# Rope weights beside the other latent weights: two products a contraction tile instead of three

**Trace summary.** The page is one execution under the profiler, slowest core; times in us unless marked ns, Lnnn a source line. Parts: engine busy times, 40 slices in busy tenths (PEclk is TensorE's granted clock), DMA queues, the critical chain, the costliest instruction groups (busy, mean ns, idle before and its releaser), DMA issues. The chain is left out here.

```text
span 1476.8 us, 24138 instructions
## 1 busy us (share of the span) xinstructions
PE 1217.0 (82%) x8148; PEld 843.0 (57%) x8148; DVE 674.9 (46%) x1859; ACT 430.6 (29%) x981; POOL 228.2 (15%) x366
## 2 busy tenths in 40 slices
PE   7887888997994998778679699999989499887770
PEld 5776677775773554444355566777567455444430
DVE  5455664444663452222263356555665435322226
ACT  3555664344310211110121144444530121111111
POOL 1111012222012222221210000000001223212113
PEclk9989999999995999998879799999989599989995
DMA  5221123411629999999650120000041999999975
GB/s 174 72 67 61 30 95 104 161 59 48 247 97 372 374 361 365 390 374 396 269 208 1 61 102 16 15 30 15 2 162 47 388 356 368 354 374 386 394 289 192
DMA packets 61413, 290.80 MB, mean 197 GB/s; under 512 B 12720, under 2 KB 23152, under 8 KB 44288
## 3 DMA queue, kind: packets, MB, share of 16 engines
q1 hardware_dynamic: 49440, 265.90, 48.7%
q0 software_dynamic: 10560, 18.90, 4.0%
q10 hardware_dynamic: 1312, 4.72, 0.8%
HBM read 275.91 MB, written 29.29 MB: 207 GB/s over the span
## 5 line engine op out<-in xcount | busy, mean ns | idle before, releaser
L1758 PE MATMUL psum<-w_gu,moe_xgT 128*64 128x256 f32 x1968 | 263.3, 413 | 66.7 <-DMA w_gu<-in_w_gate_up 54.2
L1758 PEld LDWEIGHTS psum<-w_gu,moe_xgT 128*64 128x64 f32 x1968 | 154.6, 147 | 159.1 <-issue 113.9
L199 PE MATMUL psum<-x_hi,ab_w_hi 128*128 128x288 f32 x384 | 127.3, 332 | 7.3 <-ACT ab_k_tok L725 4.7
L1806 ACT ACTIVATE moe_silu<-psum 64x256 f32<-64x256 f32 x64 | 24.1, 377 | 336.8 <-PE psum L1758 292.1
L1831 DVE COPY moe_xgT<-psum 128x512 f32<-128x512 f32 x64 | 44.3, 692 | 167.6 <-PE psum L1748 166.8
L200 PE MATMUL psum<-x_lo,ab_w_hi 128*128 128x288 f32 x384 | 116.8, 304 | 0.0
L201 PE MATMUL psum<-x_hi,ab_w_lo 128*128 128x288 f32 x384 | 116.5, 303 | 0.0
L1705 POOL DMA_INDIRECT y_d<-mix,moe_slots x60 | 55.5, 925 | 361.5 <-DVE mix L1844 355.4
L1775 PE MATMUL psum<-w_dn,moe_hidT 128*64 128x512 f32 x352 | 85.1, 604 | 2.2 <-issue 2.2
L199 PEld LDWEIGHTS psum<-x_hi,ab_w_hi 128*128 128x128 f32 x384 | 75.9, 198 | 13.7 <-issue 11.8
L1839 DVE COPY moe_hidT<-psum 128x128 f32<-128x128 f32 x64 | 18.7, 292 | 139.0 <-PE psum L1766 137.5
(11 more groups left out here) (305 smaller groups left out, 2184.9 us busy)
## 6 DMA issues: line engine op xcount, KB each, us to landing
w_gu<-in_w_gate_up SPq DMA_DIRECT2D x54, 2048.0 KB, 35.5
w_dn<-in_w_down SPq DMA_DIRECT2D x44, 1024.0 KB, 37.9
xT<-in_w_down SPq DMA_DIRECT2D x20, 1024.0 KB, 37.9
w_gu<-in_w_gate_up SPq DMA_DIRECT2D x10, 1536.0 KB, 40.3
w_gu<-in_w_out SPq DMA_DIRECT2D x4, 2048.0 KB, 8.4
combine_ys<-y_d SPq DMA_DIRECT2D x16, 512.0 KB, 8.6
xT<-in_w_gate_up SPq DMA_DIRECT2D x10, 512.0 KB, 41.7
xT<-cum_d SPq DMA_DIRECT2D x8, 544.0 KB, 6.7
```

The costliest lines, as they stand in the source:

```text
L199: nc.tensor.matmul(dst, r32(ah), r32(bh), start=first, stop=False)
L1758: last = nc.tensor.matmul(gu(s)[h * CB:(h + 1) * CB, 0:EH], xgT[:, s, j, :], gate_up_tile(k.w_gu[n], j)[:, h * EH:(h + 1) * EH], start=(j ...
```

**Starting point.**

- median of 3 runs: 1473.28 us (1471.57 to 1481.2)
- span of the profiled execution: 1476.8 us
- PE busy: 1217.0 us (82%), 8148 matmul records
- PE weight load busy: 843.0 us (57%)
- DVE, ACT, POOL busy: 674.9, 430.6, 228.2 us
- DMA: 290.80 MB, mean 197 GB/s
- combine of layer 0, TensorE from: 743.38 to 815 us

**Computes.**

```python
def mla_project(h, w_down, g_q, g_kv, w_uq, pos):
    z = h @ w_down                                    # (576, 1024) @ (1024, 672)
    cq, ckv, kr = jnp.split(z, [Q_LORA, Q_LORA + KV_LORA], axis=-1)   # 384, 256, 32
    cq = rms_norm(cq, g_q)
    ckv = rms_norm(ckv, g_kv)
    q = (cq @ w_uq).reshape(B, T, MLA_HEADS, QK_NOPE + QK_ROPE)
    ...
    kr = rope(kr, pos)
```

**Modification.**

`mix` becomes a view of the first 5 x 1024 elements a partition of a room of 8 x 672 elements, and the separate rope tile goes. The two weight arrays in device memory stay as they were; they are loaded into columns 0 to 639 and 640 to 671 of each contraction tile. The projection has two groups of eight products, of 512 and 160 columns.

```diff
-        self.mix = sb("mix", [P, NT, D])
+        mix_room = sb("mix", [P, J * DOWN])
+        self.mix = mix_room[:, 0:NT * D].rearrange("p (t d) -> p t d", t=NT)
...
-        self.w_latent = self.mix[:, :, :].rearrange("p t d -> p (t d)").rearrange("p (j n) -> p j n", j=J)
-        self.w_rope = sb("w_rope", [P, J, ROPE])
+        self.w_latent = mix_room[:].rearrange("p (j n) -> p j n", j=J)
...
-            sp.dma_start(k.w_latent, k.w_latent_d).then_inc(k.w_latent_in, 16)
-            sp.dma_start(k.w_rope[:], k.w_rope_d).then_inc(k.w_latent_in, 16)
+            sp.dma_start(k.w_latent[:, :, 0:DOWN - ROPE], k.w_latent_d).then_inc(k.w_latent_in, 16)
+            sp.dma_start(k.w_latent[:, :, DOWN - ROPE:], k.w_rope_d).then_inc(k.w_latent_in, 16)
...
-            for lo, hi, w in ((0, BANK, k.w_latent[:, :, 0:BANK]), (BANK, DOWN - ROPE, k.w_latent[:, :, BANK:]), (DOWN - ROPE, DOWN, k.w_rope)):
+            for lo, hi in ((0, BANK), (BANK, DOWN)):
                 for j in range(J):
-                    last = nc.tensor.matmul(z(t)[0:ROWS[t], lo:hi], k.xT[:, j, t * P:t * P + ROWS[t]], w[:, j, :],
+                    last = nc.tensor.matmul(z(t)[0:ROWS[t], lo:hi], k.xT[:, j, t * P:t * P + ROWS[t]], k.w_latent[:, j, lo:hi],
                                             start=(j == 0), stop=(j == J - 1))
```

**Estimate beforehand.** TensorE's work in layer 0's down projection was taken as the path: 8.55 - 1.3 = 7.2 us gained, less 0 to 1.5 us of load delay, about 6.5 us, giving 1467.0 us, range 1462.0 to 1473.0.

**After the run.** The kernel needs nearly the same time, 0.34% less.

| | before | after |
|---|---|---|
| median of 20 runs each | 1474.58 us (1469.93 to 1481.2) | 1469.58 us (1463.68 to 1472.56) |
| span of the profiled execution | 1476.8 us | 1467.7 us |
| PE busy, matmul records | 1217.0 us, 8148 | 1198.6 us, 8068 |

The ratio is 0.9966, 95% interval [0.9953, 0.998]: the kernel is about 5.0 us faster, between 2.9 and 6.9 us by the interval.

A forecast was written before the change was run, and what follows sets the result against it.

The forecast's parts named there:

- TensorE's work is the path here, with no later wait to absorb it: Combine stage ending layer 0, down projection: TensorE's work is the path to the second attention; later stages pass on about 6.5 us.
- The removed group: Down projection, five token tiles: eight rope products a tile go, 4 x 1.87 + 1.07 = 8.55 us removed.
- The added columns: Down projection: 32 columns added to each 128-column product, 0.24 us a tile, 1.2 us over five; 1.3 us in the sum.
- The load of many small pieces: Weight load before the first product: 1 to 3 us more, mostly hidden by 1.5 us of slack; 0 to 1.5 us delay.
- The way to a slower kernel that was named: Small pieces hold up weights and row loads some 10 us; first product near 755 us, kernel ends at 1475.

**Why the prediction was right, and which terms were off.**

**The main cause.** The kernel is 5.0 us faster (1474.58 to 1469.58 us, ratio 0.9966 [0.9953, 0.998]) because the projection of each tile no longer issues a third group of eight narrow products, whose records cost nearly as much as those of four times the columns (0.107 against 0.111 us). With that group taken out of the kernel before and nothing put in its place, a full tile (128 rows of tokens) went from 10.56 to 8.85 us and the kernel took 1464.52 us (ratio 0.9931 [0.9905, 0.9958]). With the new room and its loads but still three groups it took 1474.86 us, ratio 0.9998. So the gain is the group's, not the layout's. What points to the weight load as the reason for that price comes below.

**TensorE's work is the path here, with no later wait to absorb it: right.** The tiles shrank and the stage shrank with them: 63.50 to 56.68 us from the first product to the transposes behind the last tile (a part of it the clock's, see below). The next stage's first products started 10.56 us behind that point in both kernels, so they passed the gain on.

**The removed group, put at 8.55 us from durations of 1.87 and 1.07 us in the timeline: too high.** A group's first record starts while the one before it still runs, and the next group starts under the tail of its last, so the duration counts time that is not the group's own. Whole tiles with and without the group differ by 10.56 - 8.85 = 1.71 us (full tile) and 9.66 - 8.76 = 0.90 (the last, of 64 rows), 4 x 1.71 + 0.90 = 7.7 us.

**The added columns, put at 1.3 us: too low.** The 160-column record was put at 0.137 us and the 128-column record at 0.122, which is busy time divided by count and again holds a tail: with the 128-column group issued three more times, a record cost 0.111 us. The 32 further columns were so put at 0.015 us a record, and cost 0.024 (0.38 us over 16 records). The change's tiles are 0.38, 0.38, 0.39 and 0.42 us longer than those without any rope product, so about 1.9 us over five tiles. The two terms together give 5.8 us where the prediction had 7.2.

**Why a narrow product costs nearly what a four times wider one does.** At full clock a record of 32 columns took 1.71 / 16 = 0.107 us and one of 128 columns 0.111 us in full tiles; with 64 rows of tokens, hence 64 stationary columns, the 32-column record took 0.059 us and the 128-column one still 0.109. So at 32 moving columns the price follows the stationary columns, which is what a weight load as the pace would give, and not the moving ones. At 128 moving columns it no longer follows the stationary ones: a 512-column record takes (8.76 / 16) - 0.111 = 0.436 us, or 0.85 ns a column, and 128 columns at that rate are 0.109 us. The Trainium skill, "TensorE: Matmul & The Clock Gate", section "LDWEIGHTS (loading the stationary operand)", gives a weight load's time as its number of columns divided by 1.2, in ns, whatever the contraction depth. By that the estimate is 107 ns for 128 columns and 53 ns for 64. The traces agree for 128, at 107 ns, and lie 6 ns above it for 64, at 59.

**The load of many small pieces, allowed 0 to 1.5 us of delay: no delay that stands out of the scatter.** The first product came 13.44 us behind the issue of the first row loads with the change, 13.34 with the three groups and the new load, 12.97 to 13.68 in the four kernels with the old loads, and 13.70 with a single contiguous load. The rope weights landed 1.3 us before they were needed. Whether the small pieces cost something elsewhere stays open: with the two products and the single contiguous load the kernel took 1467.26 us (ratio 0.9942 [0.9925, 0.996]), a little less than with the change. The way to a slower kernel that was named, a hold-up of 10 us by the small pieces, did not occur.

**What the prediction did not see: the clock.** In the profiled execution before, the granted clock fell back to 1.2 GHz at the start of tile 1 (0.64 in the stretch from 760 to 764 us), behind eight rope products, eight transposes and 1.11 us without a product, and the tile took 12.05 us; with the change it stayed at 2.4 GHz and the tile took 9.14. Of that difference 1.6 us are the clock's, since the same three groups took 10.46 us at full clock in the run with only the new room and loads. Three traces have one rope group a tile: the kernel before shows the fall, that run and the one with the 128-column group issued four times do not, though the same rope products, transposes and wait stand ahead of tile 1 in them. None of the three traces without a group of its own for the rope columns shows a fall within the tiles. Whether the change also gains by sparing such falls in some executions stays open; the medians can't tell, with 5.0 us measured against 5.8 from the tiles at full clock.

The sum of the measured terms, 7.7 - 1.9 = 5.8 us, and the measured 5.0 (2.9 to 6.9) agree; the time lies 2.6 us above the predicted 1467.0 and inside its range of 1462.0 to 1473.0. 1.3 of these 2.6 us are the base: the kernel before measured 1473.28 us in the three runs at hand then and 1474.58 in twenty. The range was wide, 11 us for a gain of 6.5, so that the time lies in it says little of the terms; the tiles say more.

**What to carry to other kernels.**

Where float32 products with the same stationary tile follow each other, cut the moving columns into as few products as the PSUM banks allow: a leftover of 32 columns as a group of its own cost nearly what 128 columns did, here 0.107 us a record at 128 stationary columns and full clock, and beside a neighbour of 128 columns it costs 0.024 us (0.38 us over 16 records). Price a group in a back-to-back stretch by the difference of whole tiles with and without it, or by start minus start where there is only one trace (right in tile 2, 0.1 us too high in tiles 3 and 4), not by its duration or its busy time over its count; here those read 9% (1.87 for 1.71 us) and 10% (0.122 for 0.111 us) too high. An expected gain of 0.3% needs some twenty runs of each kernel, as single runs of this one scatter over 1%.

**What the runs showed of the hardware.**

The clock can fall while TensorE is busy throughout. With the 32-column group issued four times, 9.4 us of back-to-back narrow products, 100% busy by the profile, ran at a mean granted clock of 0.74, and the 3.1 us behind them at 0.50; with the 128-column group issued four times the clock stayed at 1.00 once it had risen in tile 0. That made the narrow groups the dearer ones: 1515.97 us against 1500.16, with a quarter of the columns, for the same number of extra products, and 103.42 us against 87.92 from the first product to the transposes behind the last tile. Why the narrow products let the clock fall, these runs don't show. The Trainium skill, "TensorE: Matmul & The Clock Gate", section "What's actually happening", says that the clock is set by how busy TensorE has been of late. The rise agrees: in the kernel before, behind 14.87 us without a product, the clock was 0.50 from 744 to 748 us and 1.00 from 752 on. The fall does not, if the profile's busy share is taken for that busyness: both kernels kept TensorE busy nearly throughout, and their clocks differed.

Issuing the eight remaining row loads took 9.74 us of the queue behind the weights' many pieces with the change, and 10.38 with the same loads and three groups; it took 5.93 to 6.79 us in the four kernels with the old loads and 4.26 behind the single contiguous load. The smaller constants were issued later for it. It held up nothing on the path that the traces show: from the first product on TensorE waited four times within the tiles, 3.1 us in all, in both kernels.
